# Order of the first transfers and conversions, token halves in the first weight block, and the place of one value eviction in an eight-core decoder layer

### Which function is being tuned?

```python
h = rmsnorm(x, g_mix[l])
proj = h @ w_in[l]
qr, fr, ir, gr, u = jnp.split(proj, [...], axis=-1)
zf = fr.astype(jnp.float32)
logf = jnp.log(lb + (1.0 - lb) * jax.nn.sigmoid(zf))
kk = (1.0 - lb) * jax.nn.sigmoid(-zf)
o, S = hgrn2_chunked(qq, kk, i, logf, s0)
...
x = x + concat(A, B) @ w_out
x = x + CrossAttn(RMSNorm(x), memory)
x = x + SwiGLU(RMSNorm(x))
```

### What does the change do?

Three edits. (1) `small` is loaded as the first transfer of SyncE's queue and no longer between the two heads in ScalarE's queue; ScalarE waits for it ahead of the first token conversion and no longer ahead of the first head. (2) For block 0 ScalarE converts both heads and then the two token halves; VectorE makes the remainder of the tokens by halves; TensorE does all six products of the first half and then all six of the second (same multiplies as before, in another order). (3) The eviction of values 1 stands ahead of ScalarE's table load and logarithm.

```diff
--- before.py
+++ after.py
@@ -271,6 +271,7 @@
                     sp.dma_start(*unit(n, slice(MIDDLE if n < 2 else 0, KB))).then_inc(raw_in[n % NSLOT], 16)
                     loaded[0] += 1
 
+            sp.dma_start(small[:, :], t["small"]).then_inc(small_in, 16)
             sp.dma_start(xp[:, 0, 0:HC], t["x_before"][:, 0, 0:HC]).then_inc(first_in, 16)
             sp.dma_start(xp[:, 0, HC:PRE], t["x_before"][:, 0, HC:PRE]).then_inc(xp_in[0], 16)
             for k in range(1, KB):
@@ -434,11 +435,8 @@
 
             for n in range(2):
                 act.dma_start(raw[n][:, 0:HEAD, :], t["weights"][n].rearrange("p (k c) -> p k c", k=KB)[:, 0:HEAD, :]).then_inc(head_in[n], 16)
-                if n == 0:
-                    act.dma_start(small[:, :], t["small"]).then_inc(small_in, 16)
             act.preload_act_table_set(LN_EXP)
             act.wait_ge(setup, 4)
-            act.wait_ge(small_in, 16)
 
             def head_part(n):
                 act.wait_ge(head_in[n], 16)
@@ -447,11 +445,12 @@
             for k in range(KB):
                 if k == 0:
                     head_part(0)
+                    head_part(1)
+                    act.wait_ge(small_in, 16)
                     act.wait_ge(first_in, 16)
                     act.activation(xp_hi[:, 0, 0:HC], xp[:, 0, 0:HC], ACT.Copy, scale=g_mix[:, 0:1]).then_inc(xp_hi_made, 1)
                     act.wait_ge(xp_in[0], 16)
                     act.activation(xp_hi[:, 0, HC:PRE], xp[:, 0, HC:PRE], ACT.Copy, scale=g_mix[:, 0:1]).then_inc(xp_hi_made, 1)
-                    head_part(1)
                 else:
                     act.wait_ge(xp_in[k], 16)
                     act.activation(xp_hi[:, k, :], xp[:, k, :], ACT.Copy, scale=g_mix[:, k:k + 1]).then_inc(xp_hi_made, 1)
@@ -524,11 +523,11 @@
             act.wait_ge(q_evac, H)
             act.activation(qo[:, :, :], qo[:, :, :], ACT.Silu).then_inc(qo_made, 1)
 
+            value_rows(1)
             act.preload_act_table_set(LN_EXP)
             act.wait_ge(fo_made, H)
             act.wait_ge(kp_made, H)
             act.activation(lf[:, :, :], fo[:, :, 0:OWN], ACT.Ln).then_inc(lf_made, 1)
-            value_rows(1)
             act.wait_ge(b_made, 1)
             act.activation(eb[:, :, :], b_[:, :, :], ACT.Exp).then_inc(exps_made, 1)
             act.wait_ge(de_made, 2)
@@ -664,9 +663,10 @@
                         dve.wait_ge(head_hi, n + 1)
                         dve.tensor_tensor(w_hi[4 + n][:, 0:HEAD, :], raw[n][:, 0:HEAD, :], w_hi[n][:, 0:HEAD, :].bitcast(F32),
                                           ALU.subtract).then_inc(head_lo, 1)
-                dve.wait_ge(xp_hi_made, k + 2)
-                dve.scalar_tensor_tensor(xp_lo[:, k, :], xp[:, k, :], g_mix[:, k:k + 1], xp_hi[:, k, :].bitcast(F32), ALU.mult,
-                                         ALU.subtract).then_inc(xp_lo_made, 1)
+                for n, cols in enumerate((slice(0, HC), slice(HC, PRE)) if k == 0 else (slice(0, PRE),)):
+                    dve.wait_ge(xp_hi_made, n + 1 if k == 0 else k + 2)
+                    dve.scalar_tensor_tensor(xp_lo[:, k, cols], xp[:, k, cols], g_mix[:, k:k + 1], xp_hi[:, k, cols].bitcast(F32),
+                                             ALU.mult, ALU.subtract).then_inc(xp_lo_made, 1)
                 if k == 1:
                     for n in range(2):
                         dve.wait_ge(head_hi, n + 3)
@@ -981,11 +981,11 @@
 
             own = slice(HALO, HALO + NC)
 
-            def forget(h, k, passes=range(3)):
+            def forget(h, k, passes=range(3), halves=range(2)):
 
                 for m in passes:
                     w = (whi, wlo, whi)[m](F_UNIT[h], k)
-                    for n in range(2):
+                    for n in halves:
                         cols = slice(n * HC, (n + 1) * HC)
                         last = pe.matmul(bank[F_BANK[h] + n][:, 0:HC], w, (xp_hi, xp_hi, xp_lo)[m][:, k, cols],
                                          start=k == 0 and m == 0, stop=k == KB - 1 and m == 2)
@@ -1011,18 +1011,14 @@
                 if k == MIDDLE:
                     for h in range(2):
                         parts_ready(F_UNIT[h])
-                for m, x_ready in enumerate((xp_hi_made, None, xp_lo_made)):
-                    if x_ready:
-                        pe.wait_ge(x_ready, k + 1 if m or k == 0 else k + 2)
-                    for h in range(2):
-                        if k == 0 and m < 2:
-                            pe.wait_ge((head_hi, head_lo)[m], h + 1)
-                        if k == 0 and m == 0 and h == 0:
-                            pe.matmul(bank[0][:, 0:HC], whi(F_UNIT[0], 0), xp_hi[:, 0, 0:HC], start=True, stop=False)
-                            pe.wait_ge(xp_hi_made, 2)
-                            pe.matmul(bank[1][:, 0:HC], whi(F_UNIT[0], 0), xp_hi[:, 0, HC:PRE], start=True, stop=False)
-                        else:
-                            forget(h, k, (m,))
+                for n in ((0,), (1,)) if k == 0 else ((0, 1),):
+                    for m in range(3):
+                        if m != 1:
+                            pe.wait_ge((xp_hi_made, None, xp_lo_made)[m], n[0] + 1 if k == 0 else k + 2)
+                        for h in range(2):
+                            if k == 0 and n == (0,) and m < 2:
+                                pe.wait_ge((head_hi, head_lo)[m], h + 1)
+                            forget(h, k, (m,), n)
 
             pe.wait_ge(xog_made, 1)
             own_forget(0, used)
```

### What does the profiler show before the change?

One profiled execution on the slowest core, in us unless ns is written; L12 is line 12 of the kernel. 1 busy time (PEld: TensorE's weight loads), 2 busy tenths in 40 slices (PEclk: granted clock), 3 DMA queues, 4 the chain that ended last, 5 costly groups with the idle time before them and its releaser, 6 DMA issues.

```text
span 370.9 us, 6119 instructions; the slowest of 8 cores (366.0 to 370.9 us)
## 1 busy us (share of the span) xinstructions
PE 360.4 (97%) x2658; PEld 341.3 (92%) x2658; DVE 141.5 (38%) x227; ACT 103.3 (28%) x174; POOL 35.2 (9%) x55
## 2 busy tenths in 40 slices
PE   5999999999999999999999999999999999999993
PEld 5799999887889999999999889999999999999993
DVE  0761169985002579721365662141212122111102
ACT  2647575075012297110042241003101010020001
POOL 0010031061000008100300000020000000000001
PEclk9699999999999999999999999999999999999998
DMA  7999952600005699828999544799999888889601
GB/s 165 329 337 308 337 190 64 221 0 2 0 0 224 170 312 186 277 88 302 300 299 324 205 191 151 222 311 320 331 322 316 293 274 301 311 287 302 234 2 57
DMA packets 24534, 82.20 MB, mean 222 GB/s; under 512 B 4265, under 2 KB 5417, under 8 KB 23483
## 3 DMA queue, kind: packets, MB, share of 16 engines
q1 hardware_dynamic: 23931, 81.39, 68.6%
q10 hardware_dynamic: 576, 0.42, 0.4%
HBM read 78.59 MB, written 3.21 MB: 221 GB/s over the span
## 4 chain that ended last, share of the span: by engine, by line
PE 86%; DVE 5%; DMA 2%; issue 2%; POOL 2%; ACT 2%; DVEq 0%; ACTq 0%
PE pm L979 37%; PE pm L1306 11%; PE pm L990 8%; PE pm L1084 3%; PE pm L1085 2%; PE pm L1086 2%; DMA raw<-in_weights 2%; PE pm L1143 2%; PE pm L1145 2%; PE pm L1144 2%; PE pm L1223 2%; PE pm L1224 2%; PE pm L1225 2%; PE pm L1111 2%; DVE zt L690 2%
## 5 line engine op out<-in xcount | busy, mean ns | idle before, releaser
L979 PE MATMUL pm<-xg,raw 128*128 128x129 f32 x832 | 93.6, 274 | 0.0
L979 PEld LDWEIGHTS pm<-xg,raw 128*128 128x128 f32 x832 | 93.2, 191 | 0.0
L1306 PE MATMUL pm<-s,raw 128*128 128x129 f32 x352 | 39.5, 274 | 0.0
L1306 PEld LDWEIGHTS pm<-s,raw 128*128 128x128 f32 x352 | 39.4, 191 | 0.0
L420 ACT ACTIVATE w_hi<-raw 128x1024 fp32r<-128x1024 f32 (+1 forms) x24 | 23.6, 1014 | 46.2 <-DMA raw<-in_weights 30.8
L941 DVE TENSOR_TENSOR ab<-pm,rb 128x258 f32<-128x258 f32 x22 | 9.3, 427 | 62.1 <-PE pm L979 56.9
L990 PE MATMUL pm<-xp_hi,w_hi 128*128 128x448 f32 x126 | 32.1, 389 | 0.4 <-ACT w_hi L445 0.4
L644 DVE TENSOR_TENSOR w_lo<-raw,w_hi 128x1024 fp32r<-128x1024 f32 x20 | 25.3, 1278 | 7.6 <-ACT w_hi L420 7.4
L990 PEld LDWEIGHTS pm<-xp_hi,w_hi 128*128 128x128 f32 x126 | 24.9, 201 | 3.1 <-ACT w_hi L445 0.9
L618 ACT ACTIVATE ab<-ab 128x129 f32<-128x129 f32 x22 | 6.8, 312 | 63.5 <-DVE ab L941 63.5
L979 PE MATMUL pm<-xog,raw 128*128 128x129 f32 (+1 forms) x192 | 23.2, 278 | 0.0
(11 more groups left out here) (238 smaller groups left out, 520.4 us busy)
## 6 DMA issues: line engine op xcount, KB each, us to landing
raw<-in_weights SPq DMA_DIRECT2D x124, 512.0 KB, 6.1
xp<-in_x_before SPq DMA_DIRECT2D x7, 448.0 KB, 11.3
xt<-in_x_rows SPq DMA_DIRECT2D x3, 1024.0 KB, 20.5
xt<-in_x_rows SPq DMA_DIRECT2D x2, 512.0 KB, 20.6
mem<-in_mem SPq DMA_DIRECT2D x1, 1024.0 KB, 5.2
kc<-in_cache_k SPq DMA_DIRECT2D x1, 1024.0 KB, 6.6
vc<-in_cache_v SPq DMA_DIRECT2D x1, 1024.0 KB, 9.8
out_mem_k<-kT SPq DMA_DIRECT2D x1, 1024.0 KB, 11.7
```

What stands on the lines that cost most here:

```text
L979: last = pe.matmul(out, raw[u % NSLOT][:, k, :], x[:, k, cols], start=k == 0, stop=k == KB - 1)
L1306: last = pe.matmul(bank[DOWN_BANK[d]][:, 0:NC], raw[u % NSLOT][:, k, :], s[:, j, :], start=j == 0, stop=j == FB - 1)
```

### What were the times without the change?

| | |
|---|---|
| median time (2 runs) | 371.92 us (371.72 to 372.13) |
| profiled execution: time | 372.61 us |
| profiled execution: span of the slowest core (7) | 370.9 us |
| spans of all cores | 366.0 to 370.9 us |
| mean granted TensorE clock, by core | 0.987 (core 7) to 0.998 (core 3) |
| TensorE busy | 360.4 us, 97% of the span |
| VectorE, ScalarE, GpSimd busy | 141.5, 103.3, 35.2 us |
| TensorE in the chain that ended last | 86% of the span |

### What happened to the run time?

New time over old: 0.9916, so faster.

The changed kernel is faster: the ratio of its time to that of the kernel before is 0.9916, with a 95% interval of 0.989 to 0.9943. Of about 372.3 us that is 3.1 us (2.1 to 4.1), where 0.6 us had been forecast; the forecast's middle, 371.3 us, and its lower end, 369.5 us, both lie above the median of 368.88 us (368.11 to 370.74).

The account below looks back on a forecast made before the run. TensorE, busy 97% of the span, was taken to set the time; 371.9 less 0.4 (eviction wait) less 0.2 (start) gave 371.3 us, 8 times in 10 between 369.5 and 373.0.

Parts of the forecast that it names:

- the whole start: Start of the kernel, up to TensorE's gap-free multiplies: sooner weights against a later first multiply, worth 0 to 0.2 us.
- The bound: Whole span: TensorE sets the time, busy 97% of it, with its remaining long waits at the start.
- The step that failed: Start, ScalarE's queue: second stripe's weights issued about 0.45 us sooner, landing 1 to 1.5 us earlier, near 9.1.
- The rest of the chain: Start: after the weights land, conversion 0.42 us and token conversion 0.65, so the first multiply comes at 10.2 us.
- the trade that the forecast weighed: Start, TensorE: first multiply at 10.2 us, later than 9.16, but twelve multiplies then run without the two holes.
- The clock: Start, slowest core: longer idle can't cost its clock, already 0.50 from about 10 to 16 us; other cores can spare 3 to 5.
- a sooner rise: Start, TensorE's clock: if it rose sooner, up to 2 us could be gained.
- The value eviction: Second value eviction, due before the logarithm's input is ready: moving it ahead removes TensorE's 0.4 us wait.

### Why the time fell by more than forecast

The forecast gave the whole start 0 to 0.2 us; it brought more than 2. The main cause of the gain is the place of the 28 KB of small vectors (the gains and bounds). Moved alone, from between the two weight heads in ScalarE's queue to the front of SyncE's, they make the average core 2.05 us faster (mean span 368.8 to 366.8 us); put back there in the otherwise changed kernel, they cost more than the whole gain (366.0 to 369.6 us). The head is the first two blocks of a weight unit, the part that TensorE needs first.

- **The bound was seen rightly.** TensorE sets the end, and its gaps lay at the start. On core 7, the slowest before, the first two weight units were finished at 32.93 us before and at 29.79 after, and nothing later gave the difference back (span 370.9 and 366.9 us).
- **The step that failed: how much sooner the second head lands once the vectors are out of its way ("1 to 1.5 us earlier, near 9.1").** The estimate read the obstacle's price from the 2 us between the vectors' landing and the second head's. On core 7 the second head was converted at 10.37 us before and at 6.37 after, in both cases as soon as it had landed: 4 us sooner. Over the cores the median went from 9.4 to 6.2. With one more 28 KB transfer between the heads in the changed kernel, 2.2 us of this came back, whether it had 128 rows or 14. The rest of the chain was predicted well: conversion 0.42 us, token half 0.65, then the first multiply. It only began 2.7 us sooner than thought, and the first multiply came at 7.40 us, not at 10.2; with it went the trade that the forecast weighed, a later first multiply against fewer holes. What stood ahead in ScalarE's queue thus delayed the head by 2 to 3 us in the median; whether by its own service or by the head's later issue stays open. The Trainium skill, page "DMA: Bandwidth & Descriptors", section "Queues, rings and completion order", says that each DMA engine takes the queues in turn, packet by packet, and takes up one queue's entries in order. The delay agrees with that, but no trace here shows the turns.
- **The clock was taken as lost, and it was the larger part on the latest core.** The forecast argued that a longer idle stretch could not hurt core 7, which already ran at half clock from about 10 to 16 us, and named a sooner rise only as an aside worth up to 2 us; the sum put it at nothing. But the idle stretch became shorter, not longer: 1.20 us before the first multiply instead of 2.25 and further gaps. The granted clock of that core stayed at 1.00. With 17 warm-up multiplies in place of 12 in the kernel before, and nothing else changed, all cores kept the clock with data as late as before: the mean span fell by 1.0 us (± 0.5), and the first two units were done at 29.2 us in the median instead of 30.6, on the latest core at 30.8 instead of 32.9. With the vectors moved alone all cores kept the clock as well, and the mean span was another 1.1 us shorter: that is the sooner data.
- **The value eviction: right mechanism, size too small.** The forecast subtracted the 0.4 us of TensorE's wait as the profile lists it; moved alone, the eviction shortened the rest of the program from 331.4 to 330.7 us. Such a row counts from the recorded end of the last multiply, and recorded multiplies overlap (0.39 us each, 0.23 us apart), so part of the stall lies under the record: from start to start it is 0.64 us. The Trainium skill, page "TensorE: Matmul & The Clock Gate", section "Step-by-step: what each phase is for", says that the drain of one multiply overlaps the fill of the next, so that a stream is faster than the latency of one suggests; these records agree (0.23 us apart, 0.39 us each).
- **The token halves and the heads' order are not the cause.** With the vectors put back they were a loss: the mean span was 369.6 us (± 0.5), where the early eviction alone gave 367.8 (± 0.8), and all eight cores lost the clock instead of five. In that order TensorE's first multiply waits for both heads (10.0 us in the median, before 8.1). With the vectors moved they may add some tenths (first two units at 28.1 us in the median instead of 28.6), but two executions with the same start differed by 0.9 us there, so this stays open.
- **What was given back.** On core 7 TensorE now waits 2.0 us for later token blocks: the start is bound by the tokens' arrival there. That sooner weights alone would bring no more is argued from this wait and was not tried.
- **What stays open.** Before, the conversion of the first head waited for the vectors on every core, so moving them also brought the first multiply forward, from 8.1 us in the median to 6.6 with the vectors moved alone. How much of the 2.05 us is their own lateness and how much that of the second head, no run separates.

The sum on the average core: 2.05 us for the vectors and 0.66 us for the eviction are 2.7 of the 2.8 us between mean spans of 368.8 and 366.0 us, each span known to 0.2 to 0.4 us and the two measured in different series; so some of the close fit may be luck.

### What carries over to other kernels?

At the start of a program, look at what stands ahead of the transfer that TensorE waits for in its own queue, however small it is: here 28 KB cost 2 to 3 us until the head could be converted. Price a gap at the start together with the clock that it loses, on the slowest core; a few more warm-up multiplies showed that price without touching the data. Read a stall of pipelined multiplies from start to start (0.64 us here), not from the profile's wait (0.37 us).

### Not expected of the hardware

- A transfer of 28 KB ahead of a 128 KB one in the same queue delayed the use of that one by 2.2 to 2.3 us in the median, with 14 rows of 2048 B and with 128 rows of 224 B alike.
- The length of the idle stretch alone did not foretell the clock. After 12 warm-up multiplies, 1.9 us of idle time were followed by a fall to 1.2 GHz (core 2 of the changed kernel); after 17 in the kernel before, 2.1 us were not (core 2 there). The fall came when work had begun again: TensorE's first multiply of data came at 8.41 us, and the granted clock was 1.00 from 8.0 to 8.5 us, 0.94 in the next half microsecond and 0.50 after it. On the worst core of the kernel before, such a fall cost an estimated 2.3 us: 22.1 us for the gap-free multiplies of the first two units, where the latest core with 17 warm-up multiplies took 19.8. The three stretches of core 2 of the changed kernel (granted clock third from the right):

```profile
8.00:8.50 0.50, 0.09 (x1) 0.09 (x1) 0.37 (x2) 0.50 (x2) 0.00 (x0) 1.00 0.79 157
8.50:9.00 0.50, 0.50 (x3) 0.47 (x4) 0.50 (x2) 0.42 (x1) 0.00 (x0) 0.94 0.92 125
9.00:9.50 0.50, 0.50 (x3) 0.46 (x2) 0.50 (x2) 0.00 (x0) 0.00 (x0) 0.50 0.97 137
```
